# A decoder trunk on one core: the embedding gate by seven block products, and the last norm divided anew

## The chip, the cores and the metric

The kernel runs on one core of a Trainium2 chip. The metric is device time in microseconds (us), the median of several executions. TensorE, VectorE, ScalarE and GpSimd each work through their own instruction list and wait for one another through semaphores; SyncE (SP) issues most DMAs. The profile abbreviates the engines as PE (PEld is its weight load), DVE, ACT, POOL and SP.

## What is computed

The reference is a trunk of two layers over 256 tokens of width 1024, all in float32: attention of two kinds with shared projections, a routed mixture of 16 experts, and at the end of each layer a gated embedding of that layer's input `p`. After both layers comes a root-mean-square norm with a gain. What matters here is the end of a layer and the last norm:

```
h   = rms_norm(x, ple_norm)                    # (256, 1024)
z   = h @ w_ple_gate                           # (256, 1024) x (1024, 1024)
x   = x + sigmoid(z) * (p @ w_ple_proj)        # p: (256, 256)
...
out = rms_norm(x, final_norm)                  # after the last layer
```

The kernel writes the sigmoid as 0.5 * (1 + tanh(z/2)); the factor of the norm and the half are the scale of the tanh instruction.

## The kernel before, in words

Tokens lie in two tiles of 128 rows (t = 0, 1), columns in halves of 512, depth in eight blocks of 128. At the end of a layer TensorE transposes x in two halves (`turn_x`, L936), ScalarE and VectorE evacuate the transposes with the gain (`evac_turned`, L990 and L1270) into `hT`, and between and behind the two halves TensorE computes the products of the embedding that are still to come (`embed`, L783; number 1 and 3). Then come four gate products (`ple_gate`, L945), one for each tile and half, each of eight matmuls of 128x512 into a PSUM bank of its own. The weights come in two pieces of 2 MB, one for each column half. An f32 matmul appears in the trace as two weight loads and two MATMUL records.

In the meantime VectorE and ScalarE compute the sums of squares of x (L1665, L1142), GpSimd raises their mean to the power -0.5 (L1176), and as each bank is done ScalarE takes the tanh (L1152) and VectorE multiplies by the embedding (L1685) and adds to x (L1689).

At the end of layer 0 the next layer's norm follows in the same lists: ScalarE squares tile 0 of x (L1155), GpSimd takes the power (L1212), ScalarE writes the normalised tile (L1157), TensorE transposes it (`turn_next`, L474) in the middle of the fourth gate product, VectorE evacuates it (L1673), and layer 1 begins with the products of its first weight piece, three blocks for tile 0, the transposes of tile 1, and the rest (`kcv_block`, L525).

At the end of layer 1 the last norm follows (`last_norm`): for each tile and half VectorE takes the sum of squares (L1224) and multiplies x by the final gain (L1232); for each tile it adds up the mean (L1228), GpSimd takes the power (L1763), and VectorE scales (L1237); the second half of tile 1 is scaled by ScalarE (L1754). SP stores tile 0, then the two halves of tile 1 (L1733, L1735, L1737).

SP issues the DMAs in a fixed order. At the start it issues x, tables, the small parameters (L1718, among them p transposed), and the first weight piece in four column blocks. The order of all lists is written out by hand; there is no planner.

Of the kernel before, what the change touches and what calls it, by code (L numbers as in the profile page):

```python
# [14 lines left out]
P = 128  # L15
# [141 lines left out]
class Chain:  # L157
# [26 lines left out]
    nx_sq=2, nx_half=1, nx_ms=2, nx_rstd=2, nx_xn=2, nx_xn_dve=1, nx_turned=3, nx_hT_dve=3, nx_hT_act=4, ple_q=4, ple_kept=2, ple_z=2, ple_th=4,  # L184
    ple_x=4)


def build_trunk(nc, x_in, small_in, parts_in, table_in, fgain_in, w_in, w_out, w_ck1, w_cv1,
# [3 lines left out]
    with ctx:  # L192
# [120 lines left out]
        pv = work[:, over_from + 2 * 512:over_from + 4 * 512].rearrange("p (b n) -> p b n", b=2)  # L313
        most_i = sb("most_i", [P, 1], I32)
# [15 lines left out]
        def sem(name):  # L330
# [8 lines left out]
        small_sem = sem("small_in")  # L339

# [9 lines left out]
            ple_q ple_kept ple_z ple_th ple_x padded st_sq_act st_sq_dve st_ms st_rstd st_xn_act st_xn_dve st_turned st_hT_act st_hT_dve fin_half fin_sum fin_rstd fin_x fin_dve fin_act""".split()  # L350
        s = {n: sem("l_" + n) for n in names}
        over = [{n: sem(f"l{l}_" + n) for n in "over_ld over_g over_t over_a over_y over_x over_l over_r over_h".split()}
# [70 lines left out]

        def used(eng, l, i, j=0):

            eng.wait_ge(piece_used, PIECES * l + PAIR_PIECES * j + i + 1)


        def sp_layer(sp, l):
# [7 lines left out]
            if l < DEPTH - 1:  # L437
                for i in range(RING):
                    if i == RING - 2:

                        sp.wait_ge(s["hT_act"], cum(l, "hT_act", KT))
                        sp.wait_ge(s["hT_dve"], cum(l, "hT_dve", KT))
                        sp.wait_ge(s["ple_q"], cum(l, "ple_q", 4))
                        sp.dma_start(small[:], small_in[(l + 1) % DEPTH]).then_inc(small_sem, 16)
# [4 lines left out]
                    load_piece(sp, l + 1, i)  # L449
            else:  # L450
# [5 lines left out]
        def pe_layer(pe, l):  # L456
# [33 lines left out]

            def turned_in(event):
                pe.wait_ge(s["hT_act"], cum(l, "hT_act", KT // 2 * (event + 1)))
                pe.wait_ge(s["hT_dve"], cum(l, "hT_dve", KT // 2 * (event + 1)))

# [47 lines left out]
            else:  # L542
                arrived(P_KCV)
                pe.wait_ge(s["nx_hT_dve"], cum(l - 1, "nx_hT_dve", 2))
                pe.wait_ge(s["ple_x"], cum(l - 1, "ple_x", 3))
            for b in range(3):
                kcv_block(0, b)
# [240 lines left out]
            pe.wait_ge(s["ple_in"], cum(l, "ple_in", 16))  # L788
            embed(0)
# [117 lines left out]
            with pe.If(pe.value_load(most_i[0:1, 0:1], min_val=0, max_val=SEQ) > CAP):  # L907
# [6 lines left out]
                m.then_inc(over[l]["over_r"], 1)  # L914
                pe.wait_ge(over[l]["over_h"], KT)
                with pe.Fori(0, NG * EPG * FT) as q:
# [5 lines left out]
                    pe.wait_ge(over[l]["over_a"], q + 1)  # L922
# [17 lines left out]
            def ple_gate(n, k0=0, k1=KT):  # L940

                t, half = n // 2, n % 2
                w = slot8(P_PG + half)
                for k in range(k0, k1):
                    m = mm(ps[:, n, :], hT[:, k, t * P:(t + 1) * P], w[:, k, :], start=(k == 0), stop=(k == KT - 1))  # L945
                if k1 == KT:
                    m.then_inc(piece_used if t else s["ple_z"], 1)
# [4 lines left out]
            embed(3)  # L952
            turned_in(1)
            arrived(P_PG)
            ple_gate(0)
            arrived(P_PG + 1)
            ple_gate(1)
            ple_gate(2)
            if l < DEPTH - 1:

                ple_gate(3, 0, KT // 2)
                turn_next(l, 0)
                ple_gate(3, KT // 2, KT)
            else:
                ple_gate(3)


        def act_layer(act, l):
# [173 lines left out]
            A(xn[:, 1, :], x[:, 1, :], ACT.Square, accum_out=sq[:, 1:2]).then_inc(s["sq_act"], 1)  # L1142
            act.wait_ge(s["rstd_ready"], cum(l, "rstd_ready", 3))
            for n in range(4):
                t, half = n // 2, n % 2
                if t:
                    used(act, l, P_PG + half)
                else:
                    act.wait_ge(s["ple_z"], cum(l, "ple_z", half + 1))
# [8 lines left out]
                if l < DEPTH - 1 and n == 2:  # L1158
# [61 lines left out]
        def last_norm(dve, t, half):  # L1220

            V = nc.vector
            at = slice(half * 512, (half + 1) * 512)
            V.tensor_tensor_reduce(y[:, at], x[:, t, at], x[:, t, at], 1.0 / D, 0.0, ALU.mult, ALU.add,  # L1224
                                   fsq[:, half, t:t + 1]).then_inc(s["fin_half"], 1)
            if half:
                dve.wait_ge(s["fin_half"], 2 * t + half + 1)
                V.tensor_scalar(fms[:, t:t + 1], fsq[:, 1, t:t + 1], fsq[:, 0, t:t + 1], EPS, ALU.add, ALU.add  # L1228
                                ).then_inc(s["fin_sum"], 1)
            if t == 0 and half == 0:  # L1230
                dve.wait_ge(fgain_sem, 16)
            V.tensor_tensor(xn[:, t, at], x[:, t, at], fgain[:, at], ALU.mult).then_inc(s["fin_x"], 1)  # L1232
            if half:
                dve.wait_ge(s["fin_x"], 2 * t + half + 1)
                dve.wait_ge(s["fin_rstd"], t + 1)
                n = 512 if t == TT - 1 else D
                V.tensor_scalar(xn[:, t, 0:n], xn[:, t, 0:n], frstd[:, t:t + 1], None, ALU.mult  # L1237
                                ).then_inc(s["fin_dve"], 1)

        def dve_layer(dve, l, c):  # L1240
# [24 lines left out]
            def evac_turned(event, g):  # L1265
                for b in (1, 3):
# [446 lines left out]
        with nc.Block() as block:  # L1713
            @block.sync
            def _(sp):
# [11 lines left out]
                for i in range(1, RING):  # L1727
                    load_piece(sp, 0, i)
# [110 lines left out]
```

## Time and profile before

| | us |
|---|---|
| median of 3 executions | 838.88 (838.72 to 839.02) |
| the profiled execution | 838.09 |
| its span | 836.2 |
| TensorE busy | 818.8 (98%) |
| VectorE busy | 270.5 (32%) |
| ScalarE busy | 149.8 (18%) |
| GpSimd busy | 19.0 (2%) |

The span is the time from the first to the last instruction or transfer that the profile shows; the profiled execution's own time is 1.9 us longer. A busy time is the union of an engine's records. In a timeline a line is a run of like instructions: start, length, engine, line, operation, what it writes and reads, count, and in brackets how long the engine was idle before it and what ended that.

### The profile page before, as it was taken

How to read it: one execution, taken by the hardware profiler on the slowest of the kernel's cores; microseconds unless marked ns; L12 is line 12 of the kernel's file. 1: busy time of each engine (PE TensorE's matmuls, PEld its weight loads, DVE VectorE, ACT ScalarE, POOL GpSimd, SP SyncE). 2: the span in 40 equal slices, each digit the busy share in tenths (PEclk: the TensorE clock that was granted, in tenths of full speed). 3: DMA queues.
4: the chain of work that ended last, by engine and by line, in shares of the span. 5: the costliest groups of instructions: out<-in, count | busy, mean ns of one | idle time of the engine just before them, and what ended most of it. 6: DMA issues, size and time to landing. Idle time of an engine off the chain costs nothing.

```text
span 836.2 us, 10366 instructions
## 1 busy us (share of the span) xinstructions
PE 818.8 (98%) x4242; PEld 443.5 (53%) x4242; DVE 270.5 (32%) x864; ACT 149.8 (18%) x409; POOL 19.0 (2%) x26
## 2 busy tenths in 40 slices
PE   8999999899999999999999999998999999999996
PEld 8987664453444434434498866544444344434342
DVE  2411690322121323233250138514211122413234
ACT  3010591210001000101211018602000010000111
POOL 1000000000001010000000000000000000100000
PEclk9999999999999999999999999999999999999998
DMA  9995306769999999999545822193999999999901
GB/s 374 424 373 195 113 2 279 274 246 423 426 430 425 429 425 427 426 424 425 222 168 186 355 101 102 25 394 135 411 426 430 429 427 426 424 426 428 419 13 50
DMA packets 21649, 262.10 MB, mean 313 GB/s; under 512 B 3069, under 2 KB 3069, under 8 KB 6112
## 3 DMA queue, kind: packets, MB, share of 16 engines
q1 hardware_dynamic: 19296, 254.72, 73.7%
q10 hardware_dynamic: 1152, 5.24, 1.6%
q0 software_dynamic: 1152, 1.46, 0.5%
q8 instruction: 34, 0.56, 0.3%
q14 instruction: 15, 0.12, 0.0%
HBM read 259.95 MB, written 4.19 MB: 316 GB/s over the span
## 4 chain that ended last, share of the span: by engine, by line
PE 92%; DVE 2%; issue 2%; ACT 2%; DMA 1%; SPq 0%; POOLq 0%; POOL 0%; ACTq 0%
PE ps L852 26%; PE ps L891 13%; PE ps L499 11%; PE ps L806 7%; PE ps L717 7%; PE ps L945 5%; PE ps L506 4%; PE ps L815 4%; PE ps L525 3%; PE ps L670 2%; PE ps L696 1%; PE ps L783 1%; DMA ring<-w_in_dram 1%; PE ps L586 1%; PE ps L655 1%
## 5 line engine op out<-in xcount | busy, mean ns | idle before, releaser
L852 PE MATMUL ps<-ring,work 128*64 128x512 f32 x736 | 160.8, 593 | 0.0
L852 PEld LDWEIGHTS ps<-ring,work 128*64 128x64 f32 x736 | 52.7, 137 | 104.1 <-issue 103.6
L499 PE MATMUL ps<-hT,ring 128*128 128x256 f32 x416 | 90.7, 380 | 0.0
L499 PEld LDWEIGHTS ps<-hT,ring 128*128 128x128 f32 x416 | 78.8, 190 | 11.3 <-issue 0.8
L806 PEld LDWEIGHTS ps<-work,hT 128*128 128x128 f32 x512 | 59.0, 192 | 12.6 <-issue 12.6
L891 PE MATMUL ps<-ring,work 128*64 128x512 f32 x288 | 64.0, 596 | 0.0
L806 PE MATMUL ps<-work,hT 128*128 128x128 f32 x512 | 62.6, 278 | 0.0
L717 PE MATMUL ps<-ring,hT 128*128 128x512 f32 x128 | 57.2, 597 | 0.0
L945 PE MATMUL ps<-ring,hT 128*128 128x512 f32 x128 | 55.4, 592 | 0.0
L891 PE MATMUL ps<-work 128*64 128x512 f32 x224 | 49.8, 595 | 0.0
L1042 ACT ACTIVATE work<-work 128x128 f32<-128x128 f32 x96 | 42.8, 449 | 11.7 <-DVE work L1342 11.7
L1623 DVE COPY work<-ps 128x512 f32<-128x512 f32 x16 | 11.1, 693 | 99.0 <-PE ps L891 99.0
L945 PEld LDWEIGHTS ps<-ring,hT 128*128 128x128 f32 x128 | 24.3, 190 | 30.1 <-issue 30.1
L1612 DVE TENSOR_TENSOR work<-work,ps 128x512 f32<-128x512 f32 x16 | 11.0, 690 | 88.5 <-PE ps L852 88.5
L891 PEld LDWEIGHTS ps<-ring,work 128*64 128x64 f32 x288 | 19.8, 137 | 36.9 <-issue 36.4
L506 PE MATMUL ps<-ring,hT 128*128 128x512 f32 (+1 forms) x128 | 37.7, 447 | 0.0
L717 PEld LDWEIGHTS ps<-ring,hT 128*128 128x128 f32 x128 | 23.5, 190 | 26.6 <-issue 26.5
L1104 ACT ACTIVATE work<-ps 128x512 f32<-128x512 f32 x16 | 9.6, 599 | 155.0 <-PE ps L852 155.0
L1608 DVE SCALAR_TENSOR_TENSOR work<-work,ps 128x512 f32<-128x512 f32 x16 | 11.0, 690 | 80.8 <-ACT work L1104 80.8
L815 PE MATMUL ps<-work 128*128 128x512 f32 x80 | 36.9, 600 | 0.0
L1106 ACT ACTIVATE work<-ps 128x512 f32<-128x512 f32 x16 | 9.6, 598 | 149.4 <-PE ps L826 149.4
L852 PE MATMUL ps<-costs,work 128*64 128x512 f32 x160 | 36.0, 592 | 0.0
(215 smaller groups left out, 787.3 us busy)
## 6 DMA issues: line engine op xcount, KB each, us to landing
ring<-w_expert_up_dram SPq DMA_DIRECT2D x24, 2048.0 KB, 22.8
ring<-w_expert_gate_dram SPq DMA_DIRECT2D x22, 2048.0 KB, 19.6
ring<-w_expert_down_dram SPq DMA_DIRECT2D x18, 2048.0 KB, 28.6
work<-w_expert_down_dram SPq DMA_DIRECT2D x14, 2048.0 KB, 22.3
ring<-w_in_dram SPq DMA_DIRECT2D x9, 2048.0 KB, 15.2
costs<-w_expert_gate_dram SPq DMA_DIRECT2D x6, 2048.0 KB, 25.7
ring<-w_out_dram SPq DMA_DIRECT2D x4, 2048.0 KB, 9.1
work<-w_expert_gate_dram SPq DMA_DIRECT2D x4, 2048.0 KB, 19.7
```

The costliest lines, as they stand in the source:

```text
L499: m = mm(ps[:, bank, c:c + SEQ], w[:, k, col:col + P], hT[:, k, :], start=(k == 0), stop=(k == KT - 1))
L506: m = mm(ps[:, bank, c:c + n], hT[:, k, t * P:(t + 1) * P], w[:, k, col:col + n], start=(k == 0), stop=(k == KT - 1))
L525: m = mm(ps[:, bank, c + t * P:c + (t + 1) * P], *((wk, hk) if b < 3 else (hk, wk)), start=(k == 0), stop=(k == KT - 1))
L670: m = nc.tensor.transpose(ps[:, 2 + j % 2, c:c + P], pr[:, j % BUF_W, c:c + P], ident)
L717: m = mm(ps[:, 4 + 2 * t + half, :], hT[:, k, t * P:(t + 1) * P], slot8(P_WO0 + half)[:, k, :], start=(k == 0), stop=(k == KT - 1))
L806: m = mm(ps[:, 2 + k // 4, (k % 4) * P:(k % 4 + 1) * P], rows[:, t, k * P:(k + 1) * P], pick[:, t, :], start=(t == 0), stop=(t == 1))
L815: mm(ps[:, SCATTER_BANKS[n], :], pickT[:, t, :], y[:, half * 512:(half + 1) * 512], start=True, stop=True).then_inc(s["scattered"], 1)
L852: m = mm(ps[a * CAP:(a + 1) * CAP, b, :], xg[:, k, a * CAP:(a + 1) * CAP], w2[:, a, kp, :], start=(k == 0), stop=(k == KT - 1))
L891: m = mm(ps[a * CAP:(a + 1) * CAP, 5 + half, :], actT[:, f, a * CAP:(a + 1) * CAP], w2[:, a, f, :], start=(f == 0), stop=(f == FT - 1))
L945: m = mm(ps[:, n, :], hT[:, k, t * P:(t + 1) * P], w[:, k, :], start=(k == 0), stop=(k == KT - 1))
L1042: A(pr[:, j % BUF_W, c:c + n], cost[:, j % BUF_S, c:c + n], ACT.Exp, scale=-1.0, bias=low[:, j, t:t + 1], accum_out=den[:, j, t:t + 1]).th ...
L1623: V.tensor_copy(y[:, 512:1024], ps[:, 6, :]).then_inc(s["y_dve"], 1)
```

## The change

The gate product is cut into blocks: tokens by tile (2), depth by halves (2), columns by halves (2). Seven block products by Strassen's scheme (Winograd's form) take the place of eight. Each is four matmuls of 128x512. VectorE makes the sums that the scheme needs: four of the weights (each 128x2048; two go to `costs`, which is free then, two replace blocks of the weights in place) and four of the activations (each 128x512, into `late`). ScalarE keeps the first product in SBUF. The outputs are put together by VectorE: seven sums of 128x512, of which four are read by the tanh. The weights now come in two pieces by depth half. In layer 0 the last product of the embedding (`embed(3)`) moves behind all gate products and behind the first transposes of the next layer's norm, which themselves move behind the gate products. The half square of tile 1 in layer 0 moves behind the fourth tanh.

The small parameters are loaded in two parts, p transposed apart from the rest, at the start and for layer 1. In the last norm ScalarE takes the squares of tile 0 and of the first half of tile 1, and scales tile 0 and the first half of tile 1; VectorE takes the rest, and applies scale and gain of the last half in one instruction.

```diff
             turn_x(0)
             embed(1)
             turn_x(1)
-            embed(3)
-            turned_in(1)
+            if l == DEPTH - 1:
+                embed(3)
             arrived(P_PG)
-            ple_gate(0)
+            pe.wait_ge(s["hT_act"], cum(l, "hT_act", KT // 2 + 2))
+            pe.wait_ge(s["hT_dve"], cum(l, "hT_dve", KT // 2 + 2))
+            product(G_C11, gate_in(0, 0), gate_block(l, 0, 0)).then_inc(s["prod"], 1)
+            pe.wait_ge(s["gsum"], cum(l, "gsum", 2))
+            product(G_P5, act_sum(1), gate_sum(l, 1)).then_inc(s["prod"], 1)
+            pe.wait_ge(s["gsum"], cum(l, "gsum", 4))
+            product(G_P6, act_sum(2), gate_sum(l, 2)).then_inc(s["prod"], 1)
+            pe.wait_ge(s["gsum"], cum(l, "gsum", 6))
+            product(G_P7, act_sum(3), gate_sum(l, 3)).then_inc(s["prod"], 1)
+            pe.wait_ge(s["gsum"], cum(l, "gsum", 8))
+            product(G_P4, gate_in(1, 1), gate_sum(l, 4)).then_inc(piece_used, 1)
             arrived(P_PG + 1)
-            ple_gate(1)
-            ple_gate(2)
+            pe.wait_ge(s["gsum"], cum(l, "gsum", 7))
+            pe.wait_ge(s["comb"], cum(l, "comb", 1))
+            product(G_P5, act_sum(4), gate_block(l, 1, 1)).then_inc(s["prod"], 1)
+            pe.wait_ge(s["prod_kept"], cum(l, "prod_kept", 1))
+            product(G_C11, gate_in(0, 1), gate_block(l, 1, 0)).then_inc(piece_used, 1)
             if l < DEPTH - 1:
-                ple_gate(3, 0, KT // 2)
+                pe.wait_ge(s["comb"], cum(l, "comb", 2))
                 turn_next(l, 0)
-                ple_gate(3, KT // 2, KT)
-            else:
-                ple_gate(3)
+                embed(3)
...
@@ VectorE, ahead of the sum of squares
-            evac_turned(1, 2)
+            evac_turned(1)
+            dve.wait_ge(slot_in[SLOT_OF[l][P_PG]], 16 * (len(earlier(l, P_PG)) + 1))
+            weight_sum(1, gate_block(l, 0, 1), gate_block(l, 0, 0))
+            evac_turned(3)
...
+            act_sum(1, gate_in(1, 0), gate_in(1, 1), ALU.add)
...
+            act_sum(2, summed_in(1), gate_in(0, 0), ALU.subtract)
...
+            weight_sum(2, gate_block(l, 1, 1), gate_sum(l, 1))
+            act_sum(3, gate_in(0, 0), gate_in(1, 0), ALU.subtract)
+            weight_sum(3, gate_block(l, 1, 1), gate_block(l, 0, 1))
...
+            act_sum(4, gate_in(0, 1), summed_in(2), ALU.subtract)
...
+            weight_sum(4, gate_sum(l, 2), gate_block(l, 1, 0))
...
@@ VectorE, combining the products
+                if n == 0:
+                    dve.wait_ge(s["prod_kept"], cum(l, "prod_kept", 1))
+                    dve.wait_ge(s["prod"], cum(l, "prod", 3))
+                    do(V.tensor_tensor(gate_u2, gate_p1, ps[:, G_P6, :], ALU.add))
+                    do(V.tensor_tensor(gate_u5, gate_u2, ps[:, G_P5, :], ALU.add))
+                    dve.wait_ge(s["prod"], cum(l, "prod", 4))
+                    V.tensor_tensor(gate_c22, gate_u5, ps[:, G_P7, :], ALU.add).then_inc(s["comb"], 1)
+                    c.add(V.tensor_tensor(gate_u3, gate_u2, ps[:, G_P7, :], ALU.add))
+                elif n == 1:
+                    used(dve, l, P_PG)
+                    c.wait()
+                    V.tensor_tensor(gate_c21, gate_u3, ps[:, G_P4, :], ALU.subtract).then_inc(s["comb"], 1)
+                elif n == 2:
+                    dve.wait_ge(s["prod"], cum(l, "prod", 5))
+                    V.tensor_tensor(gate_c12, gate_u5, ps[:, G_P5, :], ALU.add).then_inc(s["comb"], 1)
+                else:
+                    used(dve, l, P_PG + 1)
+                    V.tensor_tensor(gate_c11, gate_p1, ps[:, G_C11, :], ALU.add).then_inc(s["comb"], 1)
...
@@ VectorE, behind each addition to x (n counts the four quarters)
+                if l == DEPTH - 1 and n < 2:
+                    dve.wait_ge(s["ple_x"], cum(l, "ple_x", n + 1))
+                    gained(dve, t, half)
+                if n < 3:
+                    combine(n + 1)
                 if l == DEPTH - 1:
-                    dve.wait_ge(s["ple_x"], cum(l, "ple_x", n + 1))
-                    last_norm(dve, t, half)
+                    if n == 1:
+                        last_mean(dve, 0)
...
+                    if n == 3:
+                        c.add(V.tensor_tensor_reduce(y[:, 512:D], x[:, 1, 512:D], x[:, 1, 512:D], 1.0 / D, 0.0,
+                                                     ALU.mult, ALU.add, fsq[:, 1, 1:2]))
+                        c.wait()
+                        last_mean(dve, 1)
+                        dve.wait_ge(s["fin_rstd"], 2)
+                        V.scalar_tensor_tensor(out=xn[:, 1, 512:D], in0=x[:, 1, 512:D], scalar=frstd[:, 1:2],
+                                               in1=fgain[:, 512:D], op0=ALU.mult, op1=ALU.mult
+                                               ).then_inc(s["fin_dve"], 1)
...
@@ ScalarE
+            act.wait_ge(s["prod"], cum(l, "prod", 1))
+            A(gate_p1, ps[:, G_C11, :], ACT.Copy).then_inc(s["prod_kept"], 1)
...
-                A(pth[:, n % 2, :], ps[:, n, :], ACT.Tanh, scale=rstd[:, t:t + 1]).then_inc(s["ple_th"], 1)
+                A(pth[:, n % 2, :], (gate_c22, gate_c21, gate_c12, gate_c11)[n], ACT.Tanh,
+                  scale=rstd[:, t:t + 1]).then_inc(s["ple_th"], 1)
+                if l == DEPTH - 1 and n == 1:
+                    for h in range(2):
+                        act.wait_ge(s["ple_x"], cum(l, "ple_x", h + 1))
+                        A(y[:, h * 512:(h + 1) * 512], x[:, 0, h * 512:(h + 1) * 512], ACT.Square, scale=D ** -0.5,
+                          accum_out=fsq[:, h, 0:1]).then_inc(s["fin_half"], 1)
+                if l == DEPTH - 1 and n == 2:
+                    act.wait_ge(s["fin_x"], 2)
+                    act.wait_ge(s["fin_rstd"], 1)
+                    A(xn[:, 0, :], xn[:, 0, :], ACT.Copy, scale=frstd[:, 0:1]).then_inc(s["fin_act"], 1)
+                    act.wait_ge(s["ple_x"], cum(l, "ple_x", 3))
+                    A(y[:, 0:512], x[:, 1, 0:512], ACT.Square, scale=D ** -0.5, accum_out=fsq[:, 0, 1:2]
+                      ).then_inc(s["fin_half"], 1)
...
@@ SP
-                sp.dma_start(small[:], small_in[0]).then_inc(small_sem, 16)
+                sp.dma_start(small[:, 0:SM_PT], small_in[0][:, 0:SM_PT]).then_inc(small_sem, 16)
...
                 for i in range(1, RING):
                     load_piece(sp, 0, i)
+                sp.dma_start(small[:, SM_PT:SM], small_in[0][:, SM_PT:SM]).then_inc(embed_in_sem, 16)
...
@@ SP, between the layers
-                        sp.wait_ge(s["ple_q"], cum(l, "ple_q", 4))
-                        sp.dma_start(small[:], small_in[(l + 1) % DEPTH]).then_inc(small_sem, 16)
+                        sp.dma_start(small[:, 0:SM_PT], small_in[l + 1][:, 0:SM_PT]).then_inc(small_sem, 16)
...
                     load_piece(sp, l + 1, i)
+                sp.wait_ge(s["ple_q"], cum(l, "ple_q", 4))
+                sp.dma_start(small[:, SM_PT:SM], small_in[l + 1][:, SM_PT:SM]).then_inc(embed_in_sem, 16)
```

## Rows read from the trace of the kernel before

**Rows 1.** Page, part 1: busy us, share of span, instructions.
```profile
PE 818.8 (98%) x4242; PEld 443.5 (53%) x4242; DVE 270.5 (32%) x864; ACT 149.8 (18%) x409; POOL 19.0 (2%) x26
```
**Rows 2.** Windows, layer 1's gate stage: busy us and count by engine, clock, DMA share.
```profile
800.25:827.70 27.45, 27.45 (x65) 12.17 (x64) 10.12 (x20) 2.63 (x5) 1.65 (x2) 1.00 0.05 19
```
**Rows 3.** Timeline, from the last gate product to the end.
```profile
828.34 0.69 ACT L1152 ACTIVATE work<-ps,stat 128x512 f32<-128x512 f32 x1 [6.18 <-PE ps L945]
829.06 0.69 DVE L1685 SCALAR_TENSOR_TENSOR work<-work,ps 128x512 f32<-128x512 f32 x1 [4.11 <-ACT work L1152]
...
830.51 0.69 DVE L1224 CUSTOM_DVE_ANT_0 work<-x 128x512 f32<-128x512 f32 x1
...
831.25 0.21 DVE L1228 TENSOR_SCALAR work<-work 128x1 f32<-128x1 f32 x1
831.38 0.68 DVE L1232 TENSOR_TENSOR xn<-x,ring 128x512 f32<-128x512 f32 x1
831.54 0.93 POOL L1763 TENSOR_TENSOR work<-work,tab 128x1 f32<-128x1 f32 x1 [12.81 <-DVE work L1228]
832.56 0.72 ACT L1754 ACTIVATE xn<-xn,work 128x512 f32<-128x512 f32 x1 [3.53 <-POOL work L1763]
...
833.09 0.34 SPq L1735 DMA_DIRECT2D out_dram<-xn  x1
833.48 0.43 SPq L1737 DMA_DIRECT2D out_dram<-xn  x1
```
**Rows 4.** Groups by form, VectorE: count, busy us, mean ns, idle before.
```profile
L1575 DVE SCALAR_TENSOR_TENSOR x<-xn,work,x 128x1024 f32<-128x1024 f32 x8 | 10.2, 1281 | 0.8 <-DVE x L1575 0.5
```
**Rows 5.** The gate weights' DMAs, both layers: first and last issue, landing.
```profile
L387 SPq DMA_DIRECT2D ring<-w_ple_gate_dram x4: 430/430/433, 354.0 to 764.3; - x4
...
DMA to landing us min/median/max: 26.6/29.1/31.5
```
**Rows 6.** Timeline, layer 0's gate stage and the handover to layer 1.
```profile
387.77 0.88 DVE L1270 TENSOR_SCALAR hT<-ps,small 128x256 f32<-128x256 f32 x2 [1.23 <-issue]
...
389.12 1.88 PE L783 MATMUL ps<-work,small 128*128 128x512 f32 x4
...
390.11 1.21 DVE L1665 CUSTOM_DVE_ANT_0 xn<-x 128x1024 f32<-128x1024 f32 x1
...
391.37 0.17 DVE L1670 TENSOR_SCALAR stat<-stat 128x2 f32<-128x2 f32 x1
...
406.94 1.06 ACT L1155 ACTIVATE work<-x 128x1024 f32<-128x1024 f32 x1 [1.48 <-DVE x L1689]
...
408.35 0.55 POOL L1212 TENSOR_TENSOR stat<-stat,tab 128x1 f32<-128x1 f32 x1 [16.00 <-DVE stat L1696]
408.94 1.15 ACT L1157 ACTIVATE xn<-x,stat 128x1024 f32<-128x1024 f32 x1 [0.85 <-POOL stat L1212]
...
414.87 1.04 PE L474 MATMUL ps<-tab,xn 128*128 128x128 f32 x8
...
416.01 1.29 DVE L1673 TENSOR_TENSOR hT<-ps,small 128x512 f32<-128x512 f32 x2 [2.23 <-PE ps L474]
419.18 5.52 PE L525 MATMUL ps<-hT,ring 128*128 128x128 f32 x48
```
**Rows 7.** Groups by form, GpSimd: the power of one column.
```profile
L1763 POOL TENSOR_TENSOR work<-work,tab 128x1 f32<-128x1 f32 x2 | 1.8, 924 | 28.4 <-DVE work L1228 28.4
...
L1212 POOL TENSOR_TENSOR stat<-stat,tab 128x1 f32<-128x1 f32 x2 | 1.1, 550 | 29.7 <-DVE stat L1696 16.0 <-DVE stat L1707 13.7
```
**Rows 8.** Start: TensorE's second weight block, small table's DMA, page's GB/s by slice.
```profile
11.04 3.65 PEld L525 LDWEIGHTS ps<-hT,ring 128*128 128x128 f32 x32 [0.25 <-DMA ring<-w_in_dram]
...
small<-small_dram SPq DMA_DIRECT2D x1, 560.0 KB, 5.5
...
GB/s 374 424 373 195 113 2 279 274 246 423 426 430 425 429 425 427 426 424 425 222 168 186 355 101 102 25 394 135 411 426 430 429 427 426 424 426 428 419 13 50
```
**Rows 9.** Windows behind the last matmul, columns as in rows 2.
```profile
830.00:831.00 1.00, 0.00 (x0) 0.00 (x0) 0.96 (x2) 0.00 (x0) 0.00 (x0) 1.00 0.00 0
831.00:832.00 1.00, 0.00 (x0) 0.00 (x0) 0.96 (x4) 0.00 (x0) 0.46 (x1) 0.66 0.00 0
```

More of the change, by code:

```diff
@@ L313, in build_trunk @@
         pv = work[:, over_from + 2 * 512:over_from + 4 * 512].rearrange("p (b n) -> p b n", b=2)
+        gate_s = [late[:, 0, i * 512:(i + 1) * 512] for i in range(4)]
+        gate_p1, gate_c11, gate_u2, gate_u3 = (late[:, 0, i * 512:(i + 1) * 512] for i in range(4, 8))
+        gate_u5, gate_c22, gate_c21, gate_c12 = (late[:, 1, i * 512:(i + 1) * 512] for i in range(4, 8))
         most_i = sb("most_i", [P, 1], I32)
@@ L422, in build_trunk, with gate_block, gate_sum, gate_in @@
         nrstd_part = nx[:, 6:7]
+        GATE_TILE = (1, 0)
+        GATE_HALF = (1, 0)
+        G_C11, G_P6, G_P5, G_P7, G_P4 = 4, 1, 2, 3, 0
+        def gate_block(l, r, c):
+            at = GATE_HALF[c] * SLOT // 2
+            return home(l, P_PG + r)[:, at:at + SLOT // 2]
+        def gate_sum(l, n):
+            if n == 3:
+                return gate_block(l, 0, 1)
+            if n == 4:
+                return gate_block(l, 0, 0)
+            return costs[:].rearrange("p h n -> p (h n)")[:, (n - 1) * SLOT // 2:n * SLOT // 2]
+        def gate_in(r, c):
+            t = GATE_TILE[r]
+            return hT[:, c * KT // 2:(c + 1) * KT // 2, t * P:(t + 1) * P]
         def used(eng, l, i, j=0):
@@ L788, in pe_layer @@
             pe.wait_ge(s["ple_in"], cum(l, "ple_in", 16))
+            pe.wait_ge(embed_in_sem, 16 * l + 16)
             embed(0)
@@ L938, in turn_x, with product, act_sum @@
                             m.then_inc(s["turned"], 1)
[L940 to L947, printed above, removed]
+            def product(bank, a, b):
+                w = b.rearrange("p (k n) -> p k n", n=512)
+                for k in range(KT // 2):
+                    m = mm(ps[:, bank, :], a[:, k, :], w[:, k, :], start=(k == 0), stop=(k == KT // 2 - 1))
+                return m
+            def act_sum(n):
+                return gate_s[n - 1].rearrange("p (k n) -> p k n", n=P)
             turn_x(0)
@@ L1218, in build_trunk, with gained, last_mean @@
         frstd = work[:, pr_at + 3 * TT:pr_at + 4 * TT]
-        def last_norm(dve, t, half):
-            V = nc.vector
+        def gained(dve, t, half):
             at = slice(half * 512, (half + 1) * 512)
[L1224 to L1229, printed above, removed]
             if t == 0 and half == 0:
                 dve.wait_ge(fgain_sem, 16)
[L1232 to L1238, printed above, removed]
+            nc.vector.tensor_tensor(xn[:, t, at], x[:, t, at], fgain[:, at], ALU.mult).then_inc(s["fin_x"], 1)
+        def last_mean(dve, t):
+            dve.wait_ge(s["fin_half"], t + 2)
+            nc.vector.tensor_scalar(fms[:, t:t + 1], fsq[:, 1, t:t + 1], fsq[:, 0, t:t + 1], EPS, ALU.add, ALU.add
+                                    ).then_inc(s["fin_sum"], 1)
         def dve_layer(dve, l, c):
@@ L1263, in first_norm, with evac_turned @@
                                     ).then_inc(s["st_hT_dve"], 1)
-            def evac_turned(event, g):
-                for b in (1, 3):
-                    dve.wait_ge(s["turned"], cum(l, "turned", 4 * event + b + 1))
-                    for k in (2 * b, 2 * b + 1):
-                        src = ps[:, b, (k % 2) * SEQ:(k % 2 + 1) * SEQ]
-                        V.tensor_scalar(hT[:, k, :], src, gain(g, k), None, ALU.mult
-                                        ).then_inc(s["hT_dve"], 1)
+            def evac_turned(b):
+                dve.wait_ge(s["turned"], cum(l, "turned", 4 + b + 1))
+                for k in (2 * b, 2 * b + 1):
+                    src = ps[:, b, (k % 2) * SEQ:(k % 2 + 1) * SEQ]
+                    V.tensor_scalar(hT[:, k, :], src, gain(2, k), None, ALU.mult
+                                    ).then_inc(s["hT_dve"], 1)
             if l == 0:
@@ L1751, in _ @@
                     act_layer(act, l)
-                act.wait_ge(s["fin_x"], 4)
+                act.wait_ge(s["fin_x"], 3)
                 act.wait_ge(s["fin_rstd"], TT)
-                nc.scalar.activation(xn[:, 1, 512:D], xn[:, 1, 512:D], ACT.Copy, scale=frstd[:, 1:2]
+                nc.scalar.activation(xn[:, 1, 0:512], xn[:, 1, 0:512], ACT.Copy, scale=frstd[:, 1:2]
                                      ).then_inc(s["fin_act"], 1)
@@ L1828 @@
         "w_expert_down": column_halves(w_expert_down),
-        "w_ple_gate": halves(w_ple_gate), "w_ple_proj": columns(w_ple_proj),
+        "w_ple_gate": row_blocks(w_ple_gate), "w_ple_proj": columns(w_ple_proj),
     }
```

64 lines of the change are left out of this document (42 added, 22 removed).

## The prediction

> **What bounds the kernel now.** I read the page's busy times first: the reader is to see TensorE busy for 98% of the span [rows 1]. A matmul less in the dense stretch is therefore time saved, unless another engine becomes late. Next the gate stage of layer 1 by windows: 64 weight loads in 27.45 us, 0.429 us for each half of an f32 matmul, at full clock [rows 2]. Each of the 32 matmuls thus costs 0.86 us, and a product of four (128 rows by 512 columns, half the depth) 3.43 us. Then the timeline behind that stage, where ScalarE, VectorE and GpSimd follow each other alone from 828.34 us to the last store at 833.48 us, with the span's end at 836.2 us [rows 3]. Last the timeline of layer 0's gate stage and its handover to layer 1, where TensorE goes without a gap from 389.12 to 419.18 us and further [rows 6].
>
> **TensorE's side.** 28 matmuls for 32 in each layer: 4 x 0.86 = 3.43 us less, 6.87 us in both. That is the most that can be had there; what VectorE's new work gives back is reckoned next.
>
> **VectorE's new durations.** Per layer come four sums of weights (128x2048), four sums of activations (128x512) and seven combinations (128x512). A 512-wide sum from SBUF took 0.68 us, one with a PSUM operand 0.69 us [rows 3]; I take 0.69 for all, with 0.03 us between two dependent steps (829.06 after 828.34 + 0.69). No sum as wide as 2048 is in the trace. At one column more per clock of the 256-column steps, 0.53 us per 512, it is 0.69 + 3 x 0.53 = 2.28 us. The two-input 1024-wide row, 1.28 us [rows 4], continued (0.59 per 512) gives 2.46 us; four 512-wide ones would be 2.76 us. I take 2.28, as 0.53 per 512 columns is also the step from 0.69 us to the 1.22 us of the 1024-wide sum of squares (1.21 in [rows 6]). The Trainium skill (VectorE: DVE Perf Modes, section on the TRN2 errata) states 2.291 us for an fp32 tensor_tensor of 2048; by it the sum below would be the same within 0.1 us. The weights are there: the gate's pieces land at most 31.5 us after issue, the last of them issued at 764.3 us [rows 5], so by 795.8 us; layer 0's by 386 us.
>
> **Layer 0.** VectorE has the first turned quarter out at 387.77 + 0.88 = 388.65 us [rows 6]. The projection product that stood at 389.12 us moves behind the transposes of the next layer, so the first gate product starts there instead. VectorE then, step by step: weight sum 390.96, second quarter 391.87, activation sum 392.59, another 393.31, weight sum 395.62, 396.34, 398.65, 399.37, last weight sum 401.68, sum of squares with its mean (390.11 to 391.54, so 1.43) 403.14, three combinations 405.30. TensorE's products run at 389.12 + 3.43 n: the second one waits some 0.2 us for the sum of 392.59, the third to fifth find theirs ready by 0.5 us or more. So here VectorE, not TensorE, sets what follows. First quarter: tanh (0.72 with the handover 0.75, after [rows 3]'s 0.69 to 0.72) 406.05, two steps on VectorE 407.49, combination 408.21; second quarter: tanh 408.96, two steps 410.40, third combination 411.12. ScalarE squares x from 410.43; before, the power on GpSimd began 1.41 us after such a start and the normalising copy 0.59 after that, 1.15 us long [rows 6]: the copy ends at 413.58, where it ended at 410.09 before. TensorE is through with the seventh product at 413.3 and waits 0.4 us, transposes (1.04 us) and does the moved projection (1.7 us) until 416.4. Behind the copy on ScalarE stands the third tanh: 414.33, two steps 415.77, fourth combination 416.49, two evacuations (1.29) 417.81. With 0.2 us to TensorE layer 1 begins at 418.0 us, where it began at 419.18 us: a gain of 1.2 of the possible 3.4, the rest is a wait of 1.6 us on VectorE. Bounds: with the wide sums at 2.46 us the whole chain is 0.7 us later (gain 0.5), with handovers of 0.06 on the 28 steps 0.8 more (a loss of 0.3). Were they at half price, which no row of two inputs speaks for, the chain would be TensorE's and the gain about 2.6. The second tile's transposes don't wait afterwards: its copies end near 422 us, TensorE is there at 423.5. ScalarE's copy of the first product (0.7 us) lies in its long wait for the first combination. SP's queue: the first part of layer 1's small table now waits for the activations alone and lands long before 416.5; the two weight pieces behind it follow the gate's releases, which come earlier; the second part waits for the moved projection and has behind it only pieces that wait for layer 1's own products.
>
> **Layer 1 and the last norm.** The projection stays ahead of the gate here, so VectorE has 1.7 us more room and its second combination is done near 814.4, just ahead of the fourth product, readable at 828.34 - 4 x 3.43 = 814.62 us. The seventh is readable at 824.91, for 828.34 before. Between them: c22 815.34, tanh 816.09, two steps 817.53, gain 818.25, c21 818.97, tanh 819.72, two steps 821.16, gain and c12 822.60, tanh 823.35, two steps 824.79: 0.1 us ahead of the last product. ScalarE's copy of tile 0 and its half square end near 825.5, 0.1 us before the fourth tanh is due; without that cover their excess adds itself. Tail from 824.91: combination 825.63, tanh 826.38, two steps 827.82, sum of squares with mean (830.51 to 831.46, 0.95) 828.80, power 829.43, scaled store copy on VectorE 829.52 to 830.21, first store issue 830.24, second 0.39 behind it as before (833.09, 833.48) 830.63, end 2.72 later: 833.35 for 836.2 us. Gain 2.85: 3.43, less 0.72 for the extra combination, less 0.2 for a longer last scale, plus 0.37 from GpSimd's power.
>
> That 0.37: the power of one column took 0.924 us at the end and 0.550 us in the layers [rows 7], and at the end VectorE's product of two SBUF tensors lay beside it (831.38 and 831.54, [rows 3]). Afterwards VectorE waits idle then, so I take 0.55. The Trainium skill (SBUF — State Buffer, section Who interferes with whom, and the two sides ahead of it) says why: a VectorE operation with two SBUF inputs and a GpSimd operation that reads SBUF exclude each other on a shared port pair. By that rule the tail keeps 0.55, without it 0.92 and the end is 0.37 later.
>
> **Start.** The second column block waited 0.25 us for its weights [rows 8]. The small table ahead of it shrinks from 560 KB by 512 of its 1120 columns, 256 KB, 0.62 us at the 424 GB/s of the second slice. The wait of 0.25 us goes; next late is nothing before TensorE's own order. Bounds 0 and 0.25; I take 0.25. The part cut off is issued behind five pieces of 2 MB and is not read before the layer's end.
>
> **Sum.** 0.25 + 1.2 + 2.85 = 4.3 us. The profiled execution took 838.09 us, 1.9 us around its span; its median fellows took 838.88, so I subtract there: 834.6 us (833.8 against the profiled execution).
>
> **Rivals.**
> - VectorE's chain is somewhat longer (2.46 us for a wide sum, 0.06 us for a handover): layer 0 loses 0.3, layer 1 keeps 1.7, the start 0.25: 837.2 us. For it: VectorE has no slack in either layer. Against: its 512-wide rows repeat within 0.01 us. Chance 0.14.
> - The wide sums are really slow, 1.5 times 2.28 us, because two long SBUF streams share something with TensorE's loads or with a neighbour; place: layer 0 from 388.65 us, layer 1 from 798.4. Each adds 1.14 us, 4.6 us per layer, 0.2 of it covered in layer 1: 838.9 - 4.3 + 9.0 = 843.6, slower than before. It decides from 2.85 us per sum (4 x 0.57 in both layers eats 4.3). For it: GpSimd's power shows that an operation can take 1.7 times as long beside another; against: GpSimd has nothing to do during the sums, and the 512-wide sums beside full DMA and TensorE are as short as elsewhere. Chance 0.06.
> - [...] Chance 0.03.
> - The change does all it says and nothing holds it: 6.87 + 0.25 less the 0.55 of the tail, 6.6 us, 832.3 us. Against: the chain of layer 0. Chance 0.04.
>
> **Numbers.** Forecast 0.73 (833.3 to 836.4). The range 833.3 to 837.0 leaves out the two slow cases, the full gain and part of the first rival. This kernel's measurement tells 0.2%, 1.7 us, from no change: under 837.2 is faster. The first rival lies on that border: 0.09 of its 0.14 I count as faster, 0.05 as the same. Faster 0.73 + 0.04 + 0.09 = 0.86, same 0.05, slower 0.06 + 0.03 = 0.09.
>
> **What would show it.** Wide sums at 2.28 to 2.3 us; TensorE waiting some 1.6 us for VectorE ahead of layer 1's first product, which starts 1.4 us earlier than 419.18 (1.2 and the start's 0.25); the last power at 0.55 us; from the last product to the end 8.4 us. It is wrong where a product waits for its sum by more than 0.5 us, or where the first block's 0.25 us stays.

## The result, and the profile after

The changed kernel takes 832.18 us (median of 6 executions, 832.08 to 832.49). The kernel before, timed beside it, takes 838.86 us (837.93 to 839.16). The ratio is 0.9924, 95% interval 0.9913 to 0.9935: 6.7 us faster, where 4.3 us were forecast. At 832.18 us the time lies below the forecast range. The profiled execution took 832.25 us.

The head of the page, with the first part (busy us, share of the span, instructions) and the engines of the chain that ended last:

```profile
span 830.4 us, 10386 instructions
...
PE 812.0 (98%) x4226; PEld 439.9 (53%) x4226; DVE 298.6 (36%) x886; ACT 154.3 (19%) x418; POOL 18.6 (2%) x26
...
PE 93%; DVE 3%; ACT 2%; issue 2%; DMA 0%; POOL 0%; POOLq 0%; DVEq 0%; ACTq 0%
```

TensorE has 16 MATMUL records fewer, 4 matmuls of two records in each of two layers, and is busy for 6.8 us less [rows 1]; the prediction's upper limit was 6.87. VectorE is busy for 28 us more, and still only 3% of the chain is VectorE's. Of TensorE's 6.8 us the span has gained 5.8, from 836.2 to 830.4 us.

The two profiled executions split as follows. A stage begins where `turn_x` starts.

| stretch | before | after | gained | forecast |
|---|---|---|---|---|
| span's start to `turn_x` of layer 0 | 385.65 | 385.29 | 0.36 | 0.25 |
| from there to layer 1's first product | 33.53 | 30.94 | 2.59 | 1.2 |
| from there to `turn_x` of layer 1 | 376.31 | 376.36 | -0.05 | 0 |
| from there to the span's end | 40.71 | 37.81 | 2.90 | 2.85 |

One of the four differs much: the gate stage of layer 0. This is its timeline in the changed kernel, without the rows of the weight loads (start us, duration us, engine, line, operation, out<-in, shapes; in brackets the idle time before it and what ended that):

```profile
388.20 2.28 DVE L1707 TENSOR_TENSOR costs<-ring 128x2048 f32<-128x2048 f32 x1
...
388.76 3.60 PE L968 MATMUL ps<-ring,hT 128*128 128x512 f32 x8
...
390.40 0.87 DVE L1311 TENSOR_SCALAR hT<-ps,small 128x256 f32<-128x256 f32 x2
...
391.37 0.70 DVE L1710 TENSOR_TENSOR work<-hT 128x512 f32<-128x512 f32 x1
392.10 0.69 DVE L1710 TENSOR_TENSOR work<-work,hT 128x512 f32<-128x512 f32 x1
392.19 7.06 PE L968 MATMUL ps<-costs,work 128*128 128x512 f32 x16
...
392.71 2.29 DVE L1707 TENSOR_TENSOR costs<-ring,costs 128x2048 f32<-128x2048 f32 x1
394.91 0.69 DVE L1710 TENSOR_TENSOR work<-hT 128x512 f32<-128x512 f32 x1
395.51 2.28 DVE L1707 TENSOR_TENSOR ring<-ring 128x2048 f32<-128x2048 f32 x1
...
398.32 2.28 DVE L1707 TENSOR_TENSOR ring<-costs,ring 128x2048 f32<-128x2048 f32 x1
...
400.52 1.22 DVE L1734 CUSTOM_DVE_ANT_0 xn<-x 128x1024 f32<-128x1024 f32 x1
...
411.11 1.15 ACT L1205 ACTIVATE xn<-x,stat 128x1024 f32<-128x1024 f32 x1 [0.85 <-POOL stat L1260]
412.17 0.71 ACT L1187 ACTIVATE work<-work,stat 128x512 f32<-128x512 f32 x1
412.83 1.04 PE L501 MATMUL ps<-tab,xn 128*128 128x128 f32 x8
...
413.71 1.88 PE L806 MATMUL ps<-work,small 128*128 128x512 f32 x4
414.25 0.68 DVE L1766 TENSOR_TENSOR work<-work,ps 128x512 f32<-128x512 f32 x1
414.84 1.28 DVE L1742 TENSOR_TENSOR hT<-ps,small 128x512 f32<-128x512 f32 x2
...
416.23 5.04 PE L547 MATMUL ps<-hT,ring 128*128 128x128 f32 x43 [0.64 <-issue]
```

The reader is to see three things.

- TensorE goes through the seven products without a gap, 388.76 to 412.83 us, and waits once, 0.64 us, ahead of layer 1's first product, where the prediction had a wait of some 1.6 us. The profile names "issue" as what ended that wait. The row above shows the likely releaser: VectorE's evacuation ends at 414.84 + 1.28 = 416.12 us, 0.11 us earlier; experiment 3 bears it out.
- A wide sum takes 2.28 to 2.29 us, as forecast.
- The sum at 394.91 us starts before the one ahead of it ends (392.71 + 2.29 = 395.00), the one at 395.51 us before 395.60, the sum of squares at 400.52 us before 398.32 + 2.28 = 400.60. On ScalarE the tanh at 412.17 us starts before 411.11 + 1.15 = 412.26. These steps don't read what the step ahead of them writes. The sum at 392.10 us does, and starts 0.03 us behind its end (391.37 + 0.70).

The end of the changed kernel, from the last combination, which stands where TensorE's last product becomes readable (timeline, same columns; before it is [rows 3]):

```profile
822.01 0.69 DVE L1766 TENSOR_TENSOR work<-work,ps 128x512 f32<-128x512 f32 x1 [0.20 <-PE ps L968]
...
822.73 0.72 ACT L1187 ACTIVATE work<-work,stat 128x512 f32<-128x512 f32 x1 [0.17 <-DVE work L1766]
...
825.97 0.55 POOL L1873 TENSOR_TENSOR work<-work,tab 128x1 f32<-128x1 f32 x1 [5.62 <-DVE work L1278]
826.55 0.75 DVE L1800 SCALAR_TENSOR_TENSOR xn<-x,work,ring 128x512 f32<-128x512 f32 x1 [0.66 <-POOL work L1873]
...
827.72 0.43 SPq L1847 DMA_DIRECT2D out_dram<-xn  x1
```

From 822.01 to the span's end at 830.4 us are 8.4 us, as forecast, with GpSimd's power at 0.55 us.

### The profile page after: what moved, and what is told of

It is laid out like the page before. It is cut to its first block, busy times and chain, and to the rows that moved or that the text cites. A ratio compares the mean times of both kernels' runs of the same rounds, so it can differ in the third digit from the quotient of the medians.

```text
span 830.4 us, 10386 instructions
## 1 busy us (share of the span) xinstructions
PE 812.0 (98%) x4226; PEld 439.9 (53%) x4226; DVE 298.6 (36%) x886; ACT 154.3 (19%) x418; POOL 18.6 (2%) x26
## 3 DMA queue, kind: packets, MB, share of 16 engines
q0 software_dynamic: 1152, 1.46, 0.5%
## 4 chain that ended last, share of the span: by engine, by line
PE 93%; DVE 3%; ACT 2%; issue 2%; DMA 0%; POOL 0%; POOLq 0%; DVEq 0%; ACTq 0%
PE ps L876 27%; PE ps L915 14%; PE ps L521 11%; PE ps L830 7%; PE ps L740 7%; PE ps L968 5%; PE ps L528 4%; PE ps L839 4%; PE ps L547 3%; PE ps L693 2%; PE ps L719 1%; PE ps L806 1%; PE ps L609 1%; PE ps L678 1%; PE ps L850 1%
## 5 line engine op out<-in xcount | busy, mean ns | idle before, releaser
L740 PE MATMUL ps<-ring,hT 128*128 128x512 f32 x128 | 57.2, 597 | 0.0
L740 PEld LDWEIGHTS ps<-ring,hT 128*128 128x128 f32 x128 | 23.5, 190 | 26.6 <-issue 26.5
L1571 DVE TENSOR_TENSOR work<-ps,small 128x512 f32<-128x512 f32 x32 | 22.2, 693 | 40.5 <-PE ps L830 40.5
L1581 DVE TENSOR_TENSOR x<-x,ps 128x512 f32<-128x512 f32 x40 | 27.5, 687 | 11.3 <-PE ps L839 11.3
```

What stands on the lines that cost most here:

```text
L740: m = mm(ps[:, 4 + 2 * t + half, :], hT[:, k, t * P:(t + 1) * P], slot8(P_WO0 + half)[:, k, :], start=(k == 0), stop=(k == KT - 1))
L1571: V.tensor_tensor(xg[:, b * 4:b * 4 + 4, :], ps[:, 2 + b, :].rearrange("p (k n) -> p k n", k=4), gain(1, b * 4, 4).unsqueeze(2).to_broadca ...
L1581: V.tensor_tensor(xs, xs, ps[:, (7, 2, 3, 4)[n], :], ALU.add).then_inc(s["added"], 1)
```

## The experiments

The runs marked (a), (b) and (c) were each timed in one group with the kernel before, whose medians there were 838.26, 839.09 and 839.04 us; (a) ran on another chip than (b) and (c). The changed kernel was timed again in (b) and (c), not in (a).

**1. Is it the steps that need not wait? (a)** The theory: the prediction put 0.03 us behind every step of VectorE, and a step independent of the one ahead starts some 0.08 us before the recorded end instead. If so, making ten such steps wait for their predecessor must bring the forecast stage back.

```
+            dve.wait_ge(s["hT_dve"], cum(l, "hT_dve", KT // 2 + 2))
             dve.wait_ge(slot_in[SLOT_OF[l][P_PG]], 16 * (len(earlier(l, P_PG)) + 1))
             weight_sum(1, gate_block(l, 0, 1), gate_block(l, 0, 0))
+            dve.wait_ge(s["gsum"], cum(l, "gsum", 1))
             evac_turned(3)
...
+            dve.wait_ge(s["gsum"], cum(l, "gsum", 4))
             act_sum(3, gate_in(0, 0), gate_in(1, 0), ALU.subtract)
+            dve.wait_ge(s["gsum"], cum(l, "gsum", 5))
             weight_sum(3, gate_block(l, 1, 1), gate_block(l, 0, 1))
...
```

These are four of the ten; three of the others raise the count of a wait that was there already.

> The changed kernel, in which ten VectorE steps of the gate (and, in layer 0, the first evacuation behind the fourth combination) also wait for the step ahead of them, though they don't need its result. Theory: layer 0's handover is set by VectorE's chain, and the prediction was too slow there because it put 0.03 us behind every step, while a step that does not need its predecessor starts about 0.08 us before the predecessor's recorded end. Then each added wait costs about 0.11 us, layer 1's first product starts 1.0 to 1.1 us later against the start of the gate stage, the gate stage of layer 1 keeps its length (VectorE waits 1.47 us there for the fourth product), and the time is 832.2 + 1.1 = 833.3 us. Rival: TensorE sets layer 0's handover and the chain has slack; then the time stays at 832.2 us.

Measured: 833.94 us, where 833.3 was expected. The timeline of this kernel, three rows:

```profile
388.91 3.60 PE L968 MATMUL ps<-ring,hT 128*128 128x512 f32 x8
...
413.83 1.07 PE L501 MATMUL ps<-tab,xn 128*128 128x128 f32 x8 [0.43 <-ACT xn L1205]
...
417.84 3.36 PE L547 MATMUL ps<-hT,ring 128*128 128x128 f32 x28 [1.22 <-DVE hT L1747]
```

From the first gate product to layer 1's first product are 28.93 us, for 27.47 in the changed kernel: 1.46 us more, 0.15 for each of the ten, above the 0.11 expected, as three of the ten start 0.09 to 0.11 us behind the recorded end and not 0.03. The forecast had 28.88 us for this stretch (389.12 to 418.0), and the wait ahead of the transposes, forecast at 0.4 us, is there with 0.43. So the waits bring the prediction's stage back. That it agrees within 0.05 us is in part luck: three of the thirteen early steps counted below still start early here, and larger gaps elsewhere make up for them. From `turn_x` of layer 1 to the end it takes 37.82 us, for 37.81: there the waits cost nothing.

**2. Does VectorE set layer 0 and not layer 1? (a)** One activation sum more in each layer, whose result is not used.

```
             weight_sum(4, gate_sum(l, 2), gate_block(l, 1, 0))
+            V.tensor_tensor(gate_c21, gate_s[0], gate_s[1], ALU.subtract)
```

> The changed kernel with one more 512-wide sum of two SBUF tensors on VectorE behind the fourth sum of weights, in both layers; nothing uses it. Theory (VectorE's chain sets layer 0, TensorE sets layer 1): 0.61 us (0.69 less 0.08 of overlap) later in layer 0, nothing in layer 1, 832.8 us. Rival 1 (TensorE sets both): 832.2 us. Rival 2 (VectorE sets both): 833.4 us.

Measured: 832.92 us, near the 832.8 of the theory. In its timeline layer 1 begins here; the first gate product was at 389.32 us:

```profile
417.40 3.81 PE L547 MATMUL ps<-hT,ring 128*128 128x128 f32 x32 [1.04 <-DVE hT L1743]
```

The stretch is 28.08 us, 0.61 longer, the whole of the added step; layer 1's is 37.82 us, unchanged. The changed kernel's timeline shows the slack in layer 1: there VectorE waits 1.47 us for the fourth product.

```profile
811.78 0.69 DVE L1755 TENSOR_TENSOR work<-work,ps 128x512 f32<-128x512 f32 x1 [1.47 <-PE ps L968]
```

**3. Is the last 0.64 us VectorE's too? (b)** ScalarE takes the second of VectorE's two evacuations ahead of layer 1.

```
...
+                if l < DEPTH - 1 and n == 3:
+                    act.wait_ge(small_sem, 16 * (l + 1) + 16)
+                    act.wait_ge(s["nx_turned"], cum(l, "nx_turned", 1))
+                    for k in range(KT // 2, KT):
+                        A(hT[:, k, 0:P], ps[:, 1, (k - 4) * P:(k - 3) * P], ACT.Copy, scale=gain(0, k)
+                          ).then_inc(s["nx_hT_act"], 1)
...
                     evac_next(0, 0)
-                    evac_next(0, 1)
```

> The changed kernel, with ScalarE instead of VectorE taking the second half of the next layer's first transposed tile out of PSUM (four copies of 128 columns, ahead of the fourth tanh of layer 0). Theory (VectorE's chain sets the handover of layer 0 by the 0.64 us that TensorE still waits): VectorE has one evacuation of 0.64 us less between its fourth combination and layer 1's first product, which starts 0.6 us earlier, bound then by TensorE's own projection product; layer 1 is unchanged: 831.6 us. Rival (the 0.64 us is bound elsewhere, or ScalarE's copies delay the fourth tanh and by it the second tile's transposes): 832.2 us or more.

Measured: 831.80 us (831.75 to 832.10); the changed kernel beside it 832.43. Its timeline:

```profile
413.98 1.14 ACT L1189 ACTIVATE hT<-ps,small 128x128 f32<-128x128 f32 x4 [1.09 <-PE ps L501]
...
414.85 0.68 DVE L1749 TENSOR_TENSOR hT<-ps,small 128x512 f32<-128x512 f32 x1
...
415.63 5.60 PE L547 MATMUL ps<-hT,ring 128*128 128x128 f32 x48
```

The bracket is gone, and layer 1 begins at 415.63 us for 416.23, with `turn_x` at 385.31 for 385.29. The four copies hardly cost ScalarE time: the fourth tanh starts at 414.99 us, for 414.96. So the wait was VectorE's, and in layer 0 TensorE now sets the time. By its stage this kernel is 0.6 us ahead of the changed one; the medians of (b) say the same, though the changed kernel's own median moved by 0.3 us from one group to another (832.18, 832.43 and 832.47).

**4. What is the split of the small table worth? (a, c)** First the changed kernel with the table whole at the start:

```
-                sp.dma_start(small[:, 0:SM_PT], small_in[0][:, 0:SM_PT]).then_inc(small_sem, 16)
+                sp.dma_start(small[:], small_in[0]).then_inc(small_sem, 16)
...
-                sp.dma_start(small[:, SM_PT:SM], small_in[0][:, SM_PT:SM]).then_inc(embed_in_sem, 16)
...
```

> The changed kernel with the small table loaded whole at the start again; the split between the layers stays. Theory: the start loses what the traces show, 0.34 to 0.36 us, 832.5 us, with runs as close together as those of the changed kernel. Rival: the whole load ahead of the first weights is also why the kernel before varies by 1.2 us from run to run and why its profiled execution lies 0.8 us under its median; then the median comes to about 833.0 to 833.3 us with a spread of about 1 us.

Measured: 833.13 us (a) and, once more, 833.10 us (c), beside 832.47 us of the changed kernel in (c). In (a) that is the rival's figure, not the theory's 832.5 us; in (c) it is 0.63 us above the changed kernel, as the theory there had it.

> The changed kernel with the small table whole at the start, beside the changed kernel itself. Theory: half or more of its executions lie at the upper level, the median 0.5 to 0.8 us above the changed kernel's: this is the part of the gain that the prediction missed by working from one execution of the kernel before. Rival: the part of the levels is the same, and the median is 0.35 us above, as in the two profiles.

> The changed kernel once more, beside the two that follow. Theory: executions differ only ahead of 18 us, by when the first weight blocks land; with the small table split nearly all lie at the lower level, 832.1 to 832.5 us, with one in ten about 1 us above.

Then the kernel before with the split alone:

```
-                sp.dma_start(small[:], small_in[0]).then_inc(small_sem, 16)
+                sp.dma_start(small[:, 0:SM_PT], small_in[0][:, 0:SM_PT]).then_inc(small_sem, 16)
...
+                sp.wait_ge(s["ple_q"], cum(l, "ple_q", 4))
+                sp.dma_start(small[:, SM_PT:SM], small_in[l + 1][:, SM_PT:SM]).then_inc(embed_in_sem, 16)
...
```

To make room for one more semaphore, this kernel, like the changed one, also gives up two semaphores of the path for overflowing tokens, whose work others take over.

> The kernel before with the split of the small table alone, at the start and between the layers. Theory: 0.35 us less, 838.5 us, with the spread of the kernel before. Rival: the load ahead of the first weights makes the spread; then the median falls by about 1 us to 837.7 to 838.0 us and the runs lie within 0.4 us.

> The kernel before with the split alone, beside the kernel before. Theory: median 0.6 to 1 us under that of the kernel before, as the upper level goes. Rival: 0.35 us under it.

Measured: 837.91 us for 838.26 in (a), ratio 0.9995 (0.9985 to 1.0004), and 838.28 us for 839.04 in (c), ratio 0.9993 (0.9983 to 1.0002). The three comparisons within a group point one way, by 0.35, 0.63 and 0.76 us; neither interval of the split alone excludes no change, so its worth in either kernel stays open.

Executions of one kernel show why this is hard to measure. The changed kernel once more (b):

> The changed kernel itself, timed beside the others as their measure. Both theories: 832.1 to 832.5 us, runs within 0.4 us; the kernel before at two levels, near 838.2 and 838.8 us.

Measured: 832.43 us, with executions 1.27 us apart where 0.4 was expected. The profiled one took 833.33 us, 1.08 us more than the first profile. Two rows from the start, first of the execution of 832.25 us, then of that of 833.33 us:

```profile
8.79 5.75 PE L547 MATMUL ps<-hT,ring 128*128 128x128 f32 x48
```

```profile
9.32 2.02 PE L547 MATMUL ps<-hT,ring 128*128 128x128 f32 x16 [0.28 <-DMA ring<-w_in_dram]
...
11.79 3.84 PE L547 MATMUL ps<-hT,ring 128*128 128x128 f32 x32 [0.45 <-DMA ring<-w_in_dram]
```

In the second one the first two weight blocks are waited for, and `turn_x` starts at 386.40 us for 385.29: 1.11 us, the whole difference, lies ahead of 18 us. Over the thirteen profiles `turn_x` of layer 0 starts anywhere from 385.13 to 386.67 us. Two of them are of one kernel, the split alone: 385.13 us in an execution of 837.79 us, 386.67 in one of 839.28, and in the later one the first two weight blocks are waited for as above. So a kernel's time holds a term of up to 1.5 us from its start. With the table whole, 7 of 10 executions of the changed kernel took over 833.0 us, with the split 1 of 16; in (c) alone 4 of 5 and none of 5. That the split makes a late start rarer is what these counts suggest; what makes one execution start late and the next not was not found.

**5. The last norm alone (b).** The kernel before with the new last norm, its gate unchanged.

```
-                    last_norm(dve, t, half)
+                    if n < 3:
+                        gained(dve, t, half)
+                    if n == 1:
+                        last_mean(dve, 0)
...
```

> The kernel before with the last norm divided anew and nothing else of the change. Theory, by the terms of the prediction: the last power takes 0.55 instead of 0.92 us, the last scale 0.2 us more, so the tail behind the last gate product is 0.2 us shorter: 836.0 us of span for 836.2. Rival: the new division is worth more in itself (a whole step of VectorE off the tail), 0.7 us or more.

Measured: 838.46 us for 839.09, ratio 0.9993 (0.9984 to 1.0002): the times don't decide it. The timeline does, from the last tanh on:

```profile
829.15 0.69 ACT L1152 ACTIVATE work<-ps,stat 128x512 f32<-128x512 f32 x1 [3.97 <-PE ps L945]
...
832.35 0.55 POOL L1780 TENSOR_TENSOR work<-work,tab 128x1 f32<-128x1 f32 x1 [13.16 <-DVE work L1242]
832.94 0.75 DVE L1708 SCALAR_TENSOR_TENSOR xn<-x,work,ring 128x512 f32<-128x512 f32 x1 [0.66 <-POOL work L1780]
...
834.10 0.43 SPq L1754 DMA_DIRECT2D out_dram<-xn  x1
```

From the tanh to the last store's issue are 4.95 us, for 5.14 [rows 3]: 0.2 us shorter, with the power at 0.55 for 0.93 us.

**6. Why the power is short (b).** In the changed kernel's last layer VectorE gets one unused operation beside each of the two powers: beside the first a product of two SBUF tensors, beside the second one of an SBUF and a PSUM tensor.

```
                         last_mean(dve, 0)
+                        V.tensor_tensor(gate_u2, gate_p1, fgain[:, 0:512], ALU.mult)
...
                         last_mean(dve, 1)
+                        V.tensor_tensor(gate_u3, gate_p1, ps[:, G_P6, :], ALU.mult)
```

> The changed kernel with one idle 512-wide VectorE product behind each of the two last means, so that it lies beside GpSimd's power: of two SBUF tensors beside the first power, of one SBUF and one PSUM tensor beside the second; nothing uses them. Theory (the power waits for a VectorE operation of two SBUF tensors): first power 0.92 us, second 0.55 us. Rival (any busy VectorE, or the order of the end, makes it long): both 0.92 us. Third possibility (VectorE has nothing to do with it): both 0.55 us. The time moves by no more than 0.2 us.

Measured: 832.13 us, a single execution. The two places in its timeline:

```profile
819.52 0.68 DVE L1790 TENSOR_TENSOR work<-work,ring 128x512 f32<-128x512 f32 x1
819.68 0.93 POOL L1875 TENSOR_TENSOR work<-work,tab 128x1 f32<-128x1 f32 x1 [9.99 <-DVE work L1278]
...
825.69 0.68 DVE L1800 TENSOR_TENSOR work<-work,ps 128x512 f32<-128x512 f32 x1
825.85 0.55 POOL L1875 TENSOR_TENSOR work<-work,tab 128x1 f32<-128x1 f32 x1 [5.25 <-DVE work L1278]
```

Both VectorE operations take 0.68 us and cover the power's start. Beside the one with two SBUF inputs the power takes 0.93 us, beside the other 0.55; without them both powers of the changed kernel take 0.55 us. It is the second SBUF input, not a busy VectorE, that costs GpSimd 0.38 us. The Trainium skill (SBUF — State Buffer, section Who interferes with whom) says just this, that VectorE's second SBUF input comes through the read interface that GpSimd uses; the rows agree.

## Why the prediction was wrong, and where it was right

**The step that failed: "with 0.03 us between two dependent steps".** The 0.03 us was rightly read from a dependent pair, and then put behind every step of VectorE. Thirteen of the steps on layer 0's chain, twelve on VectorE and the third tanh on ScalarE, don't need the result just ahead of them, and start 0.08 to 0.09 us before its recorded end. That is 0.11 to 0.12 us for each, some 1.5 us, of which a gap of 0.10 us at 391.37 us takes back 0.07. With the start's 0.36 us added to the trace's times, the forecast can be held against them. The last wide sum ends 0.72 us earlier than forecast (400.60), the third tanh 1.09 us (412.88), the second evacuation 1.33 us (416.12), and layer 1 begins 1.41 us earlier: the drift grows along the chain, as it must where handover after handover is mis-sized. The last 0.08 is the handover to TensorE, 0.11 us where 0.2 was forecast. Experiment 1 brings the stretch back. The evidence lay in the rows before: in [rows 3] L1232 starts at 831.38 us, while L1228, whose result it doesn't read, ends at 831.25 + 0.21 = 831.46.

The Trainium skill (Perfetto Trace Analysis, section DVE / Act Engine Instruction) gives a reason: the recorded end is where the memory has acknowledged the last write, and the next instruction may begin to read when the one ahead has left the arithmetic, which is earlier. An instruction that waits for a semaphore has to wait for that acknowledged end. The rows agree, with -0.09 us for the one and +0.03 for the other.

**The second failed step: "so I subtract there".** The gain was worked out against an execution of 838.09 us and taken from the median of 838.88. The 0.79 us between them was treated as a constant of the kernel. After the change, profiled execution and median are 0.07 us apart the other way (832.25 and 832.18). And the kernel before has no such constant: in (a) its median was 838.26 us, 0.17 above that profiled execution, and in (b) 839.09, 1.00 above. That the 0.79 us is the start's is the reading that fits: profiled executions differ by up to 1.5 us in their start, and experiment 5's profile, with the start of before, took 838.63 us with `turn_x` at 386.49: 0.84 later than in the execution of 838.09 us, less the 0.2 us of its tail, would be 838.73. A trace of a median execution of before would show it, and there is none. How much of the 0.79 us the split of the small table took away, and how much was chance, experiment 4 leaves open.

**How the miss adds up.** Forecast 834.6, measured 832.18, 2.4 us apart: 1.4 in layer 0's stage, 0.1 in the start between the two profiles (0.36 for 0.25), and 0.9 from the two medians (0.79 and 0.07). Layer 1 and the middle cancel (0.05 each). Either mistake alone would have left the forecast near the low end of its range: 833.2 us with layer 0's stage right, 833.7 with the base right.

**The rivals.** The chain that is longer, and the wide sums at 1.5 times 2.28 us, are excluded by the rows above; the Trainium skill's 2.291 us (VectorE: DVE Perf Modes, section on the TRN2 errata) agrees with 2.28 to 2.29. TensorE's clock did not fall in the wait of 0.64 us: in the stretch with it and in the next it was granted at 1.00, the 2.4 GHz level (windows of the changed kernel; columns as in [rows 2]).

```profile
413.00:417.00 4.00, 3.36 (x19) 2.08 (x18) 3.93 (x7) 1.33 (x3) 0.00 (x0) 1.00 0.77 266
417.00:419.00 2.00, 2.00 (x21) 2.00 (x20) 1.36 (x4) 0.00 (x0) 0.49 (x1) 1.00 1.01 434
```

The last rival, "nothing holds it", gave 832.3 us, and the time came out there, but not by its mechanism: VectorE still held layer 0 by 0.64 us, and the start and the medians brought more than it counted. It had 0.04, because the chain of layer 0 was put against it with handovers that were too long. The range had the same root: its bounds moved the handover up to 0.06 us, and never below 0.03.

**What was right.** TensorE's 6.87 us (6.8 measured). That layer 0 is set by VectorE and layer 1 by TensorE, experiment 2. The wide sums. Layer 1 with the tail, 2.90 for 2.85 us (the four terms named add up to 2.88); within it the power at 0.55 and the last scale 0.75 us, for which 0.69 stood. What the prediction listed as signs against itself did not occur: no product waited for its sum by more than 0.5 us, and the second block's wait of 0.25 us [rows 8] was gone in the profiled execution, though not in every one (experiment 4). The start's 0.36 us for 0.25 came right more by its size than by its place. This is the first weight piece before:

```profile
9.02 5.86 PE L525 MATMUL ps<-hT,ring 128*128 128x128 f32 x48
```

Beside the 8.79 and 5.75 us of the changed kernel's row in experiment 4, 0.23 us of the gain lie ahead of the first block, and 0.11 in the blocks of which one had waited.

## What to carry to other kernels

Read the gap between two instructions of one engine separately for pairs where the second needs the first's result and for pairs where it doesn't, and price a chain with both; here 0.1 us for each of thirteen steps was 1.4 us. Interleave independent steps between dependent ones, and don't add a wait that the data doesn't ask for. Take gain and base from executions with the same start: when the profiled time and the median differ, find out first in which stretch they do.

## What the runs showed of the hardware

- In layer 0's chain of the changed kernel an independent step of VectorE or ScalarE begins 0.08 to 0.09 us before the recorded end of the one ahead of it, one that waits for it 0.03 to 0.10 us behind; ten added waits, behind which the steps start up to 0.11 us late, cost 1.46 us.
- GpSimd's one-column power takes 0.55 us, and 0.93 us where VectorE reads two SBUF tensors beside it; with a PSUM tensor as one of the two it stays at 0.55.
- Two executions of one kernel (the split alone) reached `turn_x` of layer 0 1.54 us apart, 385.13 and 386.67 us; in the later one TensorE waited for the first two weight blocks, and what follows moved with it.
